# Seven weight loads requested one a step instead of in pairs, in an eight-core encoder block

**Profile.** One profiled execution on the slowest core, in us unless ns is written; L12 is line 12 of the kernel. 1 busy time (PEld: TensorE's weight loads), 2 busy tenths in 40 slices (PEclk: granted clock), 3 DMA queues, 4 the chain that ended last, 5 costly groups with the idle time before them and its releaser, 6 DMA issues.

```text
span 1504.7 us, 23533 instructions; the slowest of 8 cores (1464.7 to 1504.7 us)
## 1 busy us (share of the span) xinstructions
PE 1350.7 (90%) x7724; PEld 670.1 (45%) x7872; DVE 788.5 (52%) x1182; ACT 599.6 (40%) x825; POOL 303.1 (20%) x236
## 2 busy tenths in 40 slices
PE   0869999899999999699999977979999999999995
PEld 0334444444555554355555543434444444444442
DVE  1434554454555554354556565655665665664633
ACT  2225555554543333233233331224444444444444
POOL 0100111111023213000000013333242423242410
PEclk9969999999999999899999997989999999999998
DMA  9825866665687677977465185557586757564621
GB/s 226 202 64 120 191 171 176 172 176 134 140 157 155 125 148 125 144 140 149 83 140 120 36 183 131 108 151 177 149 181 150 172 148 170 158 163 125 173 105 81
DMA packets 196852, 218.98 MB, mean 146 GB/s; under 512 B 85318, under 2 KB 134207, under 8 KB 195584
## 3 DMA queue, kind: packets, MB, share of 16 engines
q1 hardware_dynamic: 155664, 141.99, 36.7%
q0 software_dynamic: 28896, 41.68, 18.7%
q10 hardware_dynamic: 12176, 33.82, 7.1%
HBM read 208.19 MB, written 50.94 MB: 172 GB/s over the span
## 4 chain that ended last, share of the span: by engine, by line
PE 69%; DMA 13%; DVE 6%; SPq 6%; issue 4%; ACT 2%; DVEq 0%; ACTq 0%; POOL 0%; POOLq 0%
PE p_pj L823 11%; PE p_pj L831 8%; PE p_od L958 5%; PE p_st L978 5%; PE p_pj L842 4%; PE p_st L823 4%; PE p_pj L839 4%; PE p_st L938 3%; PE p_st L1000 3%; PE p_pj L978 3%; PE p_st L989 2%; SPq L620 2%; PE p_od L978 2%; DMA d_scr<-s_odb 2%; DMA s_masks<-pd_scr 2%
## 5 line engine op out<-in xcount | busy, mean ns | idle before, releaser
L1130 ACT ACTIVATE s_psb<-p_st 128x1024 bf16<-128x1024 f32 x192 | 182.8, 985 | 287.9 <-PE p_st L938 167.4
L831 PE MATMUL p_pj<-s_xnb,s_ws 128*128 128x320 bf16 (+3 forms) x1003 | 165.7, 315 | 0.2
L823 PE MATMUL p_pj<-s_ws,s_xnb 128*128 128x512 bf16 x664 | 159.2, 382 | 4.4 <-issue 1.8
L1582 POOL TENSOR_TENSOR s_merged<-s_mg 128x512 bf16<-128x512 f32 x64 | 86.6, 1354 | 259.7 <-DVE s_mg L1408 259.7
L1357 DVE TENSOR_TENSOR s_pmb<-s_psb,s_masks 128x1024 bf16<-128x1024 bf16 x128 | 89.5, 699 | 88.4 <-ACT s_psb L1130 64.9
L1365 DVE COPY s_odb<-p_od 128x1024 f32<-128x1024 f32 x96 | 117.1, 1219 | 35.0 <-DMA d_scr<-s_odb 31.6
L958 PE MATMUL p_od<-s_pmb,s_va 128*128 128x256 bf16 (+2 forms) x960 | 104.9, 252 | 26.1 <-DVE s_odb L1365 21.2
L1592 POOL TENSOR_TENSOR s_o<-s_o,s_o 128x512 f32<-128x512 f32 x60 | 98.3, 1638 | 142.9 <-DMA s_o<-o_scr 138.3
L1550 POOL TENSOR_SCALAR s_ws<-s_stg,s_gain 128x512 bf16<-128x512 f32 x48 | 75.4, 1580 | 254.7 <-DMA s_stg<-w_in 254.7
L831 PEld LDWEIGHTS p_pj<-s_xnb,s_ws 128*128 128x128 bf16 x1008 | 92.2, 97 | 70.9 <-issue 0.3
L1263 DVE TENSOR_TENSOR s_kb<-p_pj,s_rb 128x320 bf16<-128x320 f32 (+3 forms) x126 | 65.0, 528 | 75.5 <-PE p_pj L831 74.4
(11 more groups left out here) (195 smaller groups left out, 1999.6 us busy)
## 6 DMA issues: line engine op xcount, KB each, us to landing
o_scr<-s_odb SPq DMA_DIRECT2D x192, 128.0 KB
s_o<-o_scr SPq DMA_DIRECT2D x90, 256.0 KB, 6.4
s_rowb<-x ACTq DMA_DIRECT2D x39, 512.0 KB, 10.5
s_xt<-x_nat SPq DMA_DIRECT2D x32, 512.0 KB, 6.8
s_xnb<-x_res POOLq DMA_DIRECT2D x12, 1280.0 KB, 13.8
s_xres<-x SPq DMA_DIRECT2D x28, 512.0 KB, 5.6
out<-s_xres SPq DMA_DIRECT2D x28, 512.0 KB, 3.1
s_stg<-w_in ACTq DMA_DIRECT2D x12, 1024.0 KB, 12.8
```

The source lines that it names most:

```text
L823: ins = PE.matmul(out, lhsT=xtokens(S, t, dc), rhs=w[:, 2, dc, :] if kind == "v" else wai[:, dc, :], start=(dc == 0), stop=(dc == 7))
L831: ins = PE.matmul(out[:, 0:n], lhsT=w[:, 0, dc, 128 * p:128 * p + 128], rhs=x[:, dc, c0:c0 + n], start=(dc == 0), stop=(dc == 7))
L1130: ACT.activation(out=psb[n % 2][:, :, 0:m], in_=st_of(u, half)[:, :, 0:m], func=AF.Exp, scale=0.125).then_inc(sem("exp"), 1)
```

**Starting point.**

| | us |
|---|---|
| time, median of 3 runs | 1503.22 (1499.53 to 1508.78) |
| profiled execution, its own time | 1506.63 |
| span of its slowest core (core 0) | 1504.7 |
| spans of cores 0 to 7 | 1504.7, 1483.6, 1465.5, 1488.4, 1502.0, 1489.2, 1464.7, 1488.1 |
| TensorE busy on core 0 | 1350.7 (90%) |
| core 0, from one x request to the next: steps 12, 13, 14, 15 | 27.3, 32.3, 42.6, 32.5 |
| the same: steps 16, 17, 18, 19, 20 | 29.8, 33.5, 30.7, 29.7, 29.7 |
| VectorE's `odb` copy waiting for `d_scr` stores, 540 to 740 us, cores 0 to 7 | 30.9, 21.1, 11.6, 27.0, 29.7, 21.3, 10.8, 27.6 |
| GpSimd's DMA queue (q0) on core 0, 470 to 730 us | 18.76 MB in 47.5% of 16 engines' 260 us |
| one x tile in that stretch; one weight tile | 1280 KB; 1024 KB (as written) |
| `lwGA` loads, from issue to landing | 21.3 and 53.4 |

**Computes.**

```python
h = rmsnorm(x) * norm_gain                       # x: 4 x 8192 x 1024 float32
z = h @ w_in                                     # 1024 x 8192
a_in, a_gate, q, k, v, b_gp, g_logits = split(z)
y_a = (multiscale_pool(a_in, w_pool, pool_scale) * silu(a_gate)) @ w_proj_a
att = dilated_attention(q, k, v, rel_bias)       # (window, dilation) = (128,1), (512,4), (2048,16)
y_b = (att * silu(b_gp)) @ w_proj_b
gates = sigmoid(g_logits + b_gate)
x = x + (gates[0] * y_a + gates[1] * y_b) @ w_out
y = rmsnorm(x) * final_gain
```

**Change tried.** The points of GpSimd's program at which seven weight tiles are asked for become (12, 1), (13, 1), ... (18, 1), one a step, in the order GA1, GB0, BG, GA0, GB1, PAB0, PAB1. Before, GA1 and GB0 were asked for at the end of step 13's entries, BG and GA0 in step 14 and the others in steps 15, 16 and 17. Inside a pass the order is: x request, conversion, weight request; conversions stand at (8, 1) to (13, 1). What each tile waits for, its buffer and its size stay.

```diff
     CONV.update({(8 + n, 1): (2, n) for n in range(6)})
-    LOADW = {(8, 2): "AG", (13, 2): "GA1", (13, 3): "GB0", (14, 2): "BG", (14, 3): "GA0", (15, 1): "GB1",
-             (16, 1): "PAB0", (17, 1): "PAB1", (23, 0): "WO0", (23, 1): "WO1"}
+    LOADW = {(8, 2): "AG", (12, 1): "GA1", (13, 1): "GB0", (14, 1): "BG", (15, 1): "GA0", (16, 1): "GB1",
+             (17, 1): "PAB0", (18, 1): "PAB1", (23, 0): "WO0", (23, 1): "WO1"}
```

**Outcome.** Faster: a run takes 0.65% less time than it did.

| | before | changed |
|---|---|---|
| median of 22 runs each, us | 1499.85 | 1490.93 |
| ratio, 95% interval | | 0.9935 (0.9916 to 0.9954) |
| profiled execution: its own time | 1506.63 | 1505.02 |
| mean of the eight cores' spans in it | 1485.8 | 1477.3 |

The account below looks back on a forecast made before the run. TensorE was taken to bound the kernel, except in step 14, where it waits for a spill store. A gain of 9 us there, less 1 us in step 12, nets 8 us: 1495 us from 1503, range 1485 to 1503.

Parts of the forecast that it names:

- The stall of step 14, not the steps as such, is what can be won.: TensorE bounds unstalled steps, 29.7 us each; only step 14 waits, on a spill store that took 20.77 us to land.
- Step 14 is 12.9 us over a plain step of 29.7 us.: Step 14 lasts 42.6 us, from 582.94 to 625.52, which is 12.9 us over a plain step.
- the sum: Step 14 keeps about 4 us of its 12.9, a gain of 9 us; step 12 is charged 1 us.
- 35 us of transfers become 21, and as in step 17 about 4 us are left.: Crowd around step 14: estimated transfers fall from 35 to 21 us; step 17, which lost 3.8 us, is the nearest row.
- GA1 in step 12 costs 1 us.: Step 12: GA1 goes ahead of the next x tile and the staging of the last converted weights, charged 1 us.
- Steps 15 to 18 stay as they are.: Steps 15 to 17 still have one weight behind x; step 18 gains one, as step 16 had without a stall: 0.
- Cores 0 and 4 set the time and have most to gain, 2 and 6 little.: Cores 0 and 4 are slowest, with the long store waits; cores 2 and 6 gain little and don't set the time.
- The net of 8 us.: Whole kernel, on cores 0 and 4: 9 us gained in step 14, 1 us charged in step 12, net 8 us.
- The strongest way to a slower kernel: GA1 delays staging, GB0 slips; spill stores stall in steps 12, 13, 14, 18, 16 us against 12.9: 1507 us.

**Why the prediction was right.**

The forecast was 1495 us from 1503, a gain of 8 us; measured 0.9935 (0.9916 to 0.9954), 9.8 us of 1503.22.

**Main cause.** Before, four weight loads (each 1 MB as written) and an x tile were asked for within 13 us around the start of step 14. All DMA engines were then busy (share 1.00 in a stretch of 15 us), the stores of the denominators that the cores with long stalls waited for took 17 to 25 us to land, VectorE could not refill one of its two spill buffers, and TensorE ran dry, 0.14 us of work in 15 us on one core. The change takes two of the four loads, GA1 and GA0, out of the crowd. The time of steps 14 and 15 beyond the 57.2 us that they take on a core without a stall fell from a mean over the cores of 15.1 us to 4.6 us, and to 5.2 us in a second profile. The cause is shown from both sides: with GA1 alone taken out it was 10.3 us (ratio 0.9965, 0.9931 to 1.0); with GA0 taken out, and the three loads behind it moved along, 7.5 us (0.9965, 0.9935 to 0.9994); with all weight loads out of steps 12 to 14 it was 0.0 to 0.1 us on all eight cores. With the weight loads in place and the three broadcast loads of scale rows, which SyncE's queue issues between the stores, moved out instead, it was 15.7 us and there was no gain (1.0014, 0.9986 to 1.0043).

The Trainium skill, page "DMA: Bandwidth & Descriptors", section on queues, rings and completion order, says that each DMA engine takes turns between the queues it has work for, a packet at a time. The trace agrees as far as that the queues share the engines: the stores are on SyncE's queue and the weight loads on GpSimd's, and yet on core 7 of the kernel before a wait of 19.38 us for a `d_scr` store stood in the chain. No run here isolates the order of packets.

**Step by step.**
- *The stall of step 14, not the steps as such, is what can be won.* Right. An unstalled step has the same length before and after (29.7 us for steps 17 to 20), TensorE is busy for 29.8 of 30 us there, and the gain came out of steps 14 and 15.
- *Step 14 is 12.9 us over a plain step of 29.7 us.* Mis-sized. The plain length of step 14 is 26.8 us, and of 15 30.4 us; the 29.7 us are those of steps 17 to 20, which belong to the third dilation group and divide their work differently. On core 0 steps 14 and 15 lost 17.9 us, 15.8 in step 14, and the 2.1 us that lay in step 15 were not in the sum at all.
- *35 us of transfers become 21, and as in step 17 about 4 us are left.* The prediction took the remainder from step 17, which lost 3.8 us with an x tile, one weight load and 1.5 MB of other reads. The crowd left a mean of 4.6 and 5.2 us, so as a mean the analogy held; single cores kept 0 to 14.9 us. The gain in these two steps is larger than the 9 us of the sum, 10.5 us on the mean, for the stall before was larger than the sum had it.
- *GA1 in step 12 costs 1 us.* About right. Steps 12 and 13 took 0.5 and 0.4 us more on the mean in the two profiles of the changed kernel and 1.7 us more with GA1 alone moved, at most 3.5 us on a core, all in step 13; wherever GA1 was not in step 12 they took nothing more.
- *Steps 15 to 18 stay as they are.* Not step 15, which on single cores of the changed kernel still lost 6.4 and 10.5 us. Of the later ones nearly: steps 16 to 20 lost 2.3 us before and 0.9 and 1.1 us after, a small further gain that the sum left out. Its cause was not isolated; it goes with moving GA0 and the loads behind it (0.6 us without GA1 moved, 2.4 us with GA1 moved alone).
- *Cores 0 and 4 set the time and have most to gain, 2 and 6 little.* Wrong as a rule. The length of the stall differs from execution to execution: cores 7 and 1 were the slowest in the two profiles of the changed kernel, with 10.1 and 14.9 us left beyond the 57.2, and core 2 went from 6.4 to 9.6 us. Nor does the stall alone say which core sets the time. Before, steps 12 to 20 took 288.2 us on core 0 and 289.3 on core 7, yet their spans were 1504.7 and 1488.1 us; the difference lies behind the x request of step 21, with 693.1 and 679.4 us.
- *The net of 8 us.* That it is close to the measured 8 to 10 us is in part luck. It was added up for cores 0 and 4, and on these steps 12 to 20 became 23 and 24 us shorter in one profile and 18 and 19 in the other; the time fell by less, as it is that of the slowest of eight cores, and after the change that was another one.
- *The strongest way to a slower kernel*, a row of new stalls of 4 us in steps 12, 13, 14 and 18, did not come: the changed kernel lost at most 2.2 us in step 13 and 1.0 in step 18 on any core, and what is left of the stall lies in steps 14 and 15. (16 us against 12.9 would also have meant 1506 us and not the 1507 written.)

With both kernels timed again on one chip the mean over the cores fell by 8.8 us (1486.5 to 1477.7) and the median time by 8.1 (1502.0 to 1493.9), while steps 12 to 20 became shorter by a mean of 11.4 us in one profile and 10.7 in the other. Some 2 us are missing. Against the one profile of before, the cores took 0.7 and 1.4 us more up to step 12, where nothing was changed, and 2.2 and 0.1 us more behind the x request of step 21, the 2.2 all from core 7. These are differences between single profiles; that the change itself costs something there is not shown.

**What to carry to other kernels.**

Bulk prefetches that nobody waits for still cost time when they are asked for together: they fill the DMA engines, and a small store that frees a double buffer lands late. Count what is asked for in the time that such a store may take before its buffer is needed again, and spread the bulk loads over the regular ones. One bulk load a step is no guarantee: with all seven loads three steps later there was still one a step, and step 17 lost 4.6 us on the mean. Look for the price in the length of each step, on every core, not in the slowest core alone. Take the unstalled length of a step from a core that did not stall in that very step.

**What the runs showed of the hardware.**

- Issuing slows down in the crowd as well: SyncE's queue took about 2 to 4.7 us for a store's issue that has a median of 0.48 or 0.61 us, and 4.7 to 6.1 us on five cores for three broadcast loads that take 1.3 to 1.4 us when no weight load was asked for in steps 12 to 14. So the loads that stand between the stores look guilty in the chain of waits. Moving them away changed nothing (steps 14 and 15 lost 15.7 us against 15.1).
- The busy share of the DMA engines does not tell whether an engine will wait: core 3 had a share of 0.89 while TensorE worked 0.14 of 15 us, and 0.88, with the weight loads moved, while it worked all 15.
- After a stall TensorE is not at once at full clock. It ran dry on core 3 of the kernel before from about 605 us on; the clock was then granted at half (1.2 GHz). TensorE worked again from 619.9 us, was busy all the time from 620 us, and was still at half in 620 to 623 us and at 1.00 (2.4 GHz) from 624 us. Eight matmuls of L823, which take 1.73 us at full clock, took 2.69 us from 621.73 us on. The rows (columns: PE, PEld, DVE, ACT, POOL busy with instructions, granted TensorE clock, share of the DMA engines, GB/s):

```profile
607.00:609.00 2.00, 0.00 (x0) 0.00 (x0) 0.00 (x0) 0.00 (x0) 0.00 (x0) 0.50 1.13 161
622.00:623.00 1.00, 1.00 (x4) 0.39 (x3) 1.00 (x2) 0.00 (x0) 0.00 (x0) 0.50 0.72 166
624.00:625.00 1.00, 1.00 (x6) 0.49 (x5) 0.00 (x0) 0.49 (x1) 0.00 (x0) 1.00 0.60 138
```

- The clock can also fall while TensorE is busy: on cores 6 and 7 of the changed kernel it was 0.82 in 1420 to 1460 us, with TensorE working 39.65 and 40.00 of the 40 us, and 1.00 on cores 1, 2 and 5 (39.27, 39.11 and 38.13 us). A value between the two levels is a mixture of them. The reason is not shown.
- With all seven loads three steps later, and so all cores unstalled through steps 14 and 15, step 17 lost more (a mean of 4.6 us over its 29.7) than in the kernel before (2.1 us), although one weight tile is asked for in it in both (BG in place of PAB1). Whether that is the cores' new coincidence in time or the different source of that weight tile stays open.
